# Two transformer blocks on one core: the token scale of the conv feed-forward layers moved from VectorE to GpSimd

## What was changed

GpSimd multiplies `conv_in` by the token scale in place, for every unit; VectorE no longer does. ScalarE makes y's main part of the unit before ahead of the conv's base instead of behind it. VectorE makes the remainder of the second half of a weights' piece one piece later, behind the add and the product of the next unit (or at the down piece that follows), instead of at the end of its own unit.

```diff
--- before.py
+++ after.py
@@ -494,6 +494,14 @@
             gla_gate_(1)
             norm_power(6)
 
+            def ffn_scale(n):
+                pool.wait_ge(scale_ready, SCALE_OF[6 if n == 0 else 8] + 1)
+                for u in range(FFN_TILES):
+                    pool.wait_ge(ffn_s[0], n * FFN_TILES + u + 1)
+                    v = conv_in[:, u % 2, :, :]
+                    gp.tensor_tensor(v, v, scale.unsqueeze(1).broadcast_to([P, 2, T]), ALU.mult).then_inc(ffn_s[9], 1)
+
+            ffn_scale(0)
             norm_power(7)
 
             pool.wait_ge(tab_in, 80)
@@ -524,6 +532,7 @@
                 if it in (3, 4, 5):
                     ns_cos(it - 2)
             norm_power(8)
+            ffn_scale(1)
             norm_power(9)
 
 
@@ -1401,13 +1410,13 @@
                             gate(u - 1)
                         if g + RING < G_END:
                             hi_half(2 * (g + RING))
+                        if u:
+                            product_hi(u - 1)
                         act.wait_ge(scaled_in, at + u + 1)
                         for e in range(2):
                             r = A(conv[:, u % 2, e, :], conv_in[:, u % 2, e, :], ACT.Identity,
                                   scale=par(u, 4 + e), bias=par(u, 6 + e))
                         r.then_inc(base, 1)
-                        if u:
-                            product_hi(u - 1)
                         if g + RING < G_END:
                             hi_half(2 * (g + RING) + 1)
                     if u == units - 1:
@@ -1982,10 +1991,10 @@
                         dve.wait_ge(low, 4 * MLP_C + at + u + 1)
                         b, v = pair_bank(u), conv_in[:, u % 2, :, :]
                         V.tensor_tensor(v, ps[:, b:b + 2, 0:T], conv_small[:, u % 2, :, :], ALU.add).then_inc(freed, 1)
-                        dve.wait_ge(freed, at + u + 1)
-                        V.tensor_tensor(v, v, scale.unsqueeze(1).broadcast_to([P, 2, T]), ALU.mult).then_inc(scaled_in, 1)
                         if u:
                             product(u - 1)
+                        if (u % 2 or 0 < c <= st.ahead) and g - 1 + RING < G_END:
+                            lo_half(2 * (g - 1 + RING) + 1)
                         if g + RING < G_END:
                             lo_half(2 * (g + RING))
                         if u:
@@ -2002,17 +2011,16 @@
                             r = V.scalar_tensor_tensor(v, conv_in[:, u % 2, e, 0:T - 2], par(u, e), v,
                                                        ALU.mult, ALU.add)
                         r.then_inc(conv_done, 1)
-                        if g + RING < G_END:
-                            lo_half(2 * (g + RING) + 1)
                     if u == units - 1:
                         product(u)
                         product_lo(u)
 
                 def down(c):
+                    if c + st.ahead < st.chunks and st.up(c + st.ahead) + 1 + RING < G_END:
+                        lo_half(2 * (st.up(c + st.ahead) + 1 + RING) + 1)
                     if c < st.chunks - st.closing - 1:
                         refill(st.down(c))
 
-                dve.wait_ge(scale_ready, SCALE_OF[6 if n == 0 else 8] + 1)
                 st.run(up, down)
                 g = st.down(st.chunks - st.closing - 1) + RING
                 if g >= G_END:
```

## What the kernel has to compute

```python
def conv_ffn(h, w_up, conv_w, conv_b, w_down):      # h = rmsnorm(x, g), 256 x 1024
    u = h @ w_up                                     # 1024 -> 2 * 2816
    up = jnp.pad(u, ((0, 0), (CONV_WIDTH - 1, 0), (0, 0)))
    u = conv_b + up[:, 0:S] * conv_w[0]              # causal conv over tokens, width 3
    for j in range(1, CONV_WIDTH):
        u = u + up[:, j:j + S] * conv_w[j]
    gate, val = jnp.split(u, 2, axis=-1)
    return (jax.nn.silu(gate) * val) @ w_down        # 2816 -> 1024
```

## The kernel as it stood

| What | Value |
| --- | --- |
| median of the timed runs | 1330.83 us |
| profiled execution, its time | 1330.41 us |
| its span | 1328.7 us |
| busy: TensorE / VectorE / ScalarE / GpSimd | 1312.7 / 969.2 / 750.9 / 124.2 us |
| share of the span | 99% / 73% / 57% / 9% |
| granted TensorE clock | 0.999 of full speed |
| VectorE busy from 820 to 860 us (start of the first layer) | 39.09 of 40 us |
| VectorE busy from 900 to 940 us | 33.47 of 40 us |
| one unit from 862 us on, VectorE: add, scale, product, weights' remainder (one half), y's remainder, taps | 0.68, 0.69, 0.42, 1.22, 0.42, 0.87 + 0.88 us |
| the same unit, ScalarE: copy of the low half, two bases, y's main part | 0.58, 1.09, 0.40 us |

### Its profile

How to read it: one execution, slowest core, us unless ns; L and a number is a source line. 1 busy time by engine, 2 the same in 40 slices (tenths; PEclk the granted TensorE clock), 3 DMA queues, 4 the chain that set the end, 5 groups by cost and what they waited for, 6 DMA issues and landing times.

```text
span 1328.7 us, 20797 instructions
## 1 busy us (share of the span) xinstructions
PE 1312.7 (99%) x7581; PEld 1128.5 (85%) x7581; DVE 969.2 (73%) x1503; ACT 750.9 (57%) x1210; POOL 124.2 (9%) x123
## 2 busy tenths in 40 slices
PE   9999999999999999999999999999999999999998
PEld 8987888889988888888889888888889877888886
DVE  5767765657746657665668769998868975799885
ACT  6645554536345546454566347666657755676663
POOL 0101000002500100000001310000003233000000
PEclk9999999999999999999999999999999999999999
DMA  7535756565653464656555345566555422456661
GB/s 260 189 129 194 233 175 212 171 210 166 191 190 128 157 224 157 222 172 208 175 160 190 128 160 175 190 206 190 190 155 194 159 65 66 151 174 212 194 192 58
DMA packets 64023, 231.62 MB, mean 174 GB/s; under 512 B 7104, under 2 KB 7360, under 8 KB 63936
## 3 DMA queue, kind: packets, MB, share of 16 engines
q1 hardware_dynamic: 62208, 224.42, 52.1%
q10 hardware_dynamic: 1728, 6.00, 1.3%
HBM read 229.34 MB, written 1.05 MB: 173 GB/s over the span
## 4 chain that ended last, share of the span: by engine, by line
PE 86%; DVE 9%; ACT 3%; issue 1%; POOL 0%; POOLq 0%; DVEq 0%
PE ps L580 18%; PE ps L633 17%; PE ps L582 17%; PE ps L581 17%; PE ps L641 9%; DVE w_lo L1830 3%; DVE x_both L1850 1%; PE ps L1002 1%; DVE arena L2428 1%; PE ps L1194 1%; ACT w_hi L1300 1%; PE ps L552 1%; DVE arena L1997 1%; DVE arena L2002 1%; PE ps L1163 1%
## 5 line engine op out<-in xcount | busy, mean ns | idle before, releaser
L1830 DVE TENSOR_TENSOR w_lo<-ring,w_hi 128x1024 fp32r<-128x1024 f32 x423 | 517.9, 1256 | 132.9 <-ACT w_hi L1300 132.8
L1300 ACT ACTIVATE w_hi<-ring 128x1024 fp32r<-128x1024 f32 x423 | 431.8, 1054 | 183.3 <-PE ps L582 147.7
L633 PE MATMUL ps<-x_both,w_hi 128*128 128x512 f32 x1216 | 293.6, 392 | 1.7 <-DVE arena L1984 1.2
L633 PEld LDWEIGHTS ps<-x_both,w_hi 128*128 128x128 f32 x1216 | 223.4, 188 | 48.2 <-DVE arena L1984 2.1
L580 PE MATMUL ps<-w_hi,y_hi 128*128 128x512 f32 x560 | 220.3, 393 | 0.4 <-DVE y_lo L1882 0.4
L581 PE MATMUL ps<-w_lo,y_hi 128*128 128x512 f32 x560 | 218.3, 390 | 0.0
L582 PE MATMUL ps<-w_hi,y_lo 128*128 128x512 f32 x560 | 218.1, 390 | 0.0
L641 PEld LDWEIGHTS ps<-x_both,w_lo 128*128 128x128 f32 x1216 | 157.5, 191 | 7.0
L641 PE MATMUL ps<-x_both,w_lo 128*128 128x256 f32 x1216 | 159.6, 283 | 0.0
L582 PEld LDWEIGHTS ps<-w_hi,y_lo 128*128 128x128 f32 x560 | 105.1, 188 | 22.3
L580 PEld LDWEIGHTS ps<-w_hi,y_hi 128*128 128x128 f32 x560 | 105.3, 188 | 21.9 <-issue 0.8
(11 more groups left out here) (242 smaller groups left out, 1523.1 us busy)
## 6 DMA issues: line engine op xcount, KB each, us to landing
ring<-ws SPq DMA_DIRECT2D x424, 512.0 KB, 4.8
tab<-tables ACTq DMA_DIRECT2D x3, 572.0 KB, 5.9
rowg<-rows ACTq DMA_DIRECT2D x3, 512.0 KB, 5.8
h<-x SPq DMA_DIRECT2D x4, 256.0 KB, 6.0
out<-arena SPq DMA_DIRECT2D x4, 256.0 KB, 2.2
arena<-decay ACTq DMA_DIRECT2D x1, 768.0 KB, 9.3
sm<-small ACTq DMA_DIRECT2D x1, 642.0 KB, 4.8
arena<-narrow ACTq DMA_DIRECT2D x1, 512.0 KB, 6.8
```

The lines of the kernel that those rows point to most:

```text
L633: mm(ps[:, b + j, :], w_hi[:, s, c:c + P], x_both[:, k, :, :], start=k == 0, stop=False, skip_group_check=True)
L1300: A(w_hi[:, q // 2 % RING, c:c + HALF], ring[:, q % RAW, :], ACT.Copy).then_inc(hi_ready, 1)
L1830: V.tensor_tensor(w_lo[:, g % RING, v], ring[:, q % RAW, :], w_hi[:, g % RING, v].bitcast(F32), ALU.subtract).then_inc(lo_ready, 1)
```

## Timing with the edit

The kernel needs nearly the same time, 0.25% more.

| What | Before | After |
| --- | --- | --- |
| median of the timed runs | 1330.66 us (10 runs) | 1334.02 us (10 runs) |
| ratio after / before, 95% interval | | 1.0025 [1.0017, 1.0033] |
| span of the profiled execution | 1328.7 us | 1331.9 us |
| VectorE busy | 969.2 us | 975.7 us |
| GpSimd busy | 124.2 us | 192.7 us |

The change made the kernel 3.4 us slower. VectorE gave up 44 multiplies of 0.69 us, 30.4 us in all, and is yet busy 6.5 us longer.

The account below looks back on a forecast made before the run. TensorE bounds the kernel (busy 99%), except near the feed-forward layers' start, where VectorE holds it up. Removing two 0.55 us waits in each layer gives 1330.8 - 2.2 = 1328.6 us; forecast 1328.7, 8 in 10 between 1327.7 and 1331.0.

Parts of the forecast that it names:

- a gain of 2.2 us: Start of both feed-forward layers: TensorE's two waits for VectorE's add, 0.55 us each, 1.1 us a layer, should go.
- those waits: Near each feed-forward layer's start, TensorE waits twice for VectorE's add: 6.13 us a piece against 5.58, 0.55 us lost each.
- that number: At the feed-forward layers' start, seven up pieces follow one another with no down piece between them.
- 6.13 - 0.69 = 5.44 us: VectorE's time for a piece at a layer's start without the scale multiply, below TensorE's 5.58 us.
- two remainders at 1.22 us each: VectorE's work during GpSimd's multiply and ScalarE's bases: product, two remainders and y's remainder, 3.3 us together.
- The hand-over that it worried about: GpSimd's multiply, then ScalarE's bases of 1.1 us: taps can start some 2.8 to 3.6 us after the add.
- the worst case of GpSimd's own speed: GpSimd's scale multiply in each unit: 1.5 us, at worst 2.2 us, for a product of that size.
- this rival: GpSimd and VectorE slow each other on SBUF: multiply 3 us, piece 6.7, time 1334 us; slower by over 0.2%: 0.12.

## Review

### Why the prediction was wrong

The prediction was a gain of 2.2 us (its sum 1328.6, its forecast 1328.7 us, between 1327.7 and 1331.0); measured was a loss of 3.4 us, to 1334.02.

**Main cause.** GpSimd's multiply holds back VectorE's subtraction of the weights' remainder when both read their operands from SBUF at the same time; this exclusion is what the change ran into. In the two feed-forward layers the subtraction beside a multiply is lengthened in 37 of 44 units, to 2.32 us in most; alone it takes 1.22. So moving a 0.69 us multiply off VectorE cost VectorE 1.1 us in a unit (128 gate and 128 value channels), and its unit at the start of a layer grew from 6.13 to 6.35 us (6.13 - 0.69 + 1.10 - 0.16 = 6.38, the last term being what the new order saves). TensorE, which needs 5.57 us for a piece, then waited for VectorE's add three or four times a layer in place of twice and lost 1.4 to 1.5 us at each layer's start. With a memset of the same length (1.39 us), which reads nothing from SBUF, in the multiply's place and everything else the same, the subtraction was back at 1.22 us, the unit at 5.24 us and the time at 1328.47 us.

The Trainium skill, page "SBUF — State Buffer", section "Who interferes with whom", states this: a VectorE instruction with two SBUF inputs contends with a GpSimd instruction that reads SBUF, not with one that only writes it. The traces agree: 2.32 us beside the multiply, 1.22 us beside the memset. Its section "SBUF: two separate sides" adds that whichever starts first gets the shared port pair for the whole instruction, while the other fully blocks. The traces agree in part. With the multiply moved, where the subtraction is recorded 0.23 us ahead the multiply pays (2.14 us), and where the multiply is 0.24 us or more ahead the subtraction pays (1.79 to 2.24 us); but with the multiply 0.17 us ahead now the one paid and now the other, so the recorded starts don't tell there who got the port.

**What was right.** TensorE is bound by VectorE only at the start of each of the two layers, where pieces followed one another 6.13 us apart and not 5.57, and those waits were worth 2.2 us. With the two reorderings and the scale still on VectorE they were gone and the kernel took 1328.14 us. Its last VectorE instruction starts 2.24 us earlier in the trace (1322.57 against 1324.81 us). The prediction expected this gain from the multiply's move; it came from the reorderings without it. (Eight up pieces run ahead of the first down piece, not seven; the sum does not use that number.)

**The step that failed.** The prediction took VectorE's unit to be 6.13 - 0.69 = 5.44 us, and put two remainders at 1.22 us each beside GpSimd's multiply. Together they took 3.46 us, and the unit 6.35. The hand-over that it worried about (from VectorE's add over GpSimd's multiply and ScalarE's base back to VectorE's taps) was no problem where the subtraction paid: in one such unit the base was ready 1.4 us before the taps (827.6 against 829.0 us). In the six units where the multiply paid, VectorE waited 2.4 us for the base. Two of these are the first units of the layers, and of the 1.72 us that VectorE fell behind up to the first layer's eighth add, 0.42 arose there; the longer subtractions made the rest. The rows for a better sum were there. One row of GpSimd showed products of 128x512 at a mean of 1.5 us (three of 1.27 to 1.30 and one of 2.22) and another at 2.2 us; the prediction took 2.2 us as the worst case of GpSimd's own speed. The timeline of the kernel before, around the one of 2.22 us, shows what ran beside it:

```profile
1051.54 1.22 DVE L1830 TENSOR_TENSOR w_lo<-ring,w_hi 128x1024 fp32r<-128x1024 f32 x1
...
1051.70 2.22 POOL L514 TENSOR_TENSOR arena<-arena,tab 128x512 f32<-128x512 f32 x1 [1.52 <-DVE arena L1877]
```

The multiply started during a subtraction of weights and ended 1.16 us after it (1053.92 against 1052.76 us). That fits the exclusion, with GpSimd as the one that pays. The subtraction's own durations in the kernel before (ns; minimum, median, maximum) show the other case:

```profile
L1830 DVE TENSOR_TENSOR w_lo<-ring,w_hi x423: 1205/1219/2457, 8.9 to 1306.9; 128x1024 fp32r<-128x1024 f32 x141
```

The longest starts at 1008.47 us, during a GpSimd sum (1007.49 to 1009.84 us), and ends 1.09 us after it.

**The other side.** The prediction named this rival, GpSimd and VectorE slowing each other, priced it at 1334 us, and gave slower a chance of 0.12. Its mechanism was the right one in kind, but it charged the multiply where mostly the subtraction paid: it took 3 us for the multiply, 6.7 us for a unit and 1.7 us lost at each layer's start; measured were mostly 1.41 us, 6.35 us and 1.4 to 1.5 us. That its time agrees so closely is partly luck.

**What the change's parts are worth.** The reorderings alone: 2.6 us faster (1328.14 us). The move alone, in the old order: 44 us slower (1374.71 us), where ScalarE made y's main part behind the base, VectorE waited for it 41.4 us in the first layer and 36.8 in the second, and TensorE's granted clock fell to half for 17 and 14 us of the two; what each of these is worth was not separated. Both together: 3.4 us slower. With the reorderings VectorE's waits for y's main part went down to 1.1 us in all, and the exclusion remained.

### What to carry to other kernels

Before moving an elementwise operation from VectorE to GpSimd, list the VectorE instructions that will run beside it: each that reads two operands from SBUF, as the subtraction here, may be lengthened by the rest of GpSimd's instruction, or the other way round. So count the moved instruction's time as freed only where its new neighbours are not lengthened (beside the memset here none was). Look first for an instruction in the old trace whose maximum is far above its median, and see what ran beside the long ones. When a change has two parts, price each alone: here the small reordering held the whole gain.

### What was not expected of the hardware

- The cost is close to the whole of what is left of the multiply: 1.1 us on a 1.22 us subtraction in 29 units, 0.58 to 1.02 us in eight where the subtraction starts later, and nothing beside the memset.
- Which of the two pays is not always told by the recorded starts: with the multiply moved alone, each time with the multiply 0.17 us ahead, the subtraction took 2.31 us at 821 us and the multiply 2.54 us at 835 us. What decides it stays open.
- VectorE's add, which reads one operand from PSUM and one from SBUF, kept its 0.68 us in all kernels, as did the taps their 0.47 to 0.48; but GpSimd's multiply waits for the add, and the taps wait for the multiply, so neither ran beside it and they say nothing on the exclusion.
